# The expert stage's token row in PSUM throughout, its v rows summed half by VectorE and half by TensorE, and the trunk run as blocks 0, 1, and 2 with 3

## The diff under test

The groups become (0), (1) and (2, 3), so that the trunk's weights are loaded three times. The token row and the high half of the sum stay in PSUM for the whole run. Each v row's low 512 columns now go to TensorE and its high 512 to VectorE, and TensorE takes its half after VectorE has taken the other. ScalarE builds 16 diagonals for a head instead of 8. The trunk keeps 4 rotating PSUM banks instead of 5 and one more, and the weight ring 3 slots instead of 4. Some scratch buffers are laid over others to fit.

```diff
@@ -28,7 +28,7 @@
 
 SEQ, D = 512, 1024
 NBLK = SEQ // P
-GROUPS = ((0, 1), (2, 3))
+GROUPS = ((0,), (1,), (2, 3))
 GMAX = max(len(g) for g in GROUPS)
 DC = D // P
 H, NOPE, ROPE, VD = 8, 64, 32, 64
@@ -40,21 +40,21 @@
 XH, XD = 4, 256
 PH, KEYS, TOPK = 8, 128, 16
 CW = 256
-W_SLOTS = 4
+W_SLOTS = 3
+MEM_FIRST = 1 if len(GROUPS[0]) == 1 else 2
 ROWS = 12
 UNROLL = 3
-BANKS = 5
+BANKS = 4
+TOKEN_BANK = 4
 SUM_BANK = 6
 HEAD_STEPS = 2 * TOPK + 1
-DVE_PICKS = [k for k in range(TOPK) if k % 2 == 0]
-PE_PICKS = [k for k in range(TOPK) if k not in DVE_PICKS]
-DVE_ROWS = TOPK + len(DVE_PICKS)
-PE_ROWS = len(PE_PICKS)
+HALF = D // 2
+DIAGS = 8
 PE_LAG = 5
 EARLY = 8
 FINAL_FROM = NBLK * PH - 2
 LAG = 2
-SCRATCH = 3840
+SCRATCH = 1920
 EPS = 1e-6
 NEG = -1e30
 LOW = -3.0e38
@@ -112,7 +112,7 @@
     for g in range(len(GROUPS)):
         out += [(g, "in", c) for c in range(3)]
         memory = [(g, kind, h) for h in range(XH) for kind in ("xk", "xv")] if g == 0 else []
-        out += memory[:1] + [(g, "uq", 0), (g, "uq", 1), (g, "ukv", 0)] + memory[1:]
+        out += memory[:MEM_FIRST] + [(g, "uq", 0), (g, "uq", 1), (g, "ukv", 0)] + memory[MEM_FIRST:]
         for h in range(RH):
             out += [(g, "qk", h), (g, "vg", h)]
         out += [(g, "o", c) for c in range(4)]
...
@@ -221,8 +221,8 @@
 
     nb = len(GROUPS[g])
     kinds = (["mp"] * 3 + (["pre"] * 2 + ["mla"] * H) * nb + ["ret"] * (RH * nb) + ["gap"] * 3 + ["add"] * 4
-             + ["gap"] + ["x"] * (XH * nb) + ["gap"] + ["add"] * 4 + ["gap"] * 2 + ["choose"] * (4 * PH))
-    return kinds + ["late"] * PH if g == len(GROUPS) - 1 else kinds
+             + ["gap"] + ["x"] * (XH * nb) + ["gap"] + ["add"] * 4 + ["gap"] * 2 + ["choose"] * ((nb + 2) * PH))
+    return kinds + ["late"] * (PH * (nb - 1)) if g == len(GROUPS) - 1 else kinds
 
 
 def step_plan():
@@ -231,7 +231,10 @@
 
 
 
-    places = [[(g, i, SHARES[kind]) for i, kind in enumerate(places_of(g))] for g in range(len(GROUPS))]
+    def share(g, kind):
+        return SHARES[kind] * (len(GROUPS[g]) / 2 if kind in ("mp", "add") else 1)
+
+    places = [[(g, i, share(g, kind)) for i, kind in enumerate(places_of(g))] for g in range(len(GROUPS))]
     starts = [places_of(g).index("choose") + 3 for g in range(len(GROUPS))]
     plan = {(g, i): range(0) for of_group in places for g, i, _ in of_group}
     for g, blocks in enumerate(GROUPS):
@@ -256,10 +259,17 @@
 
 
     last = len(GROUPS) - 1
-    out = {(g + 1, i): (h, GROUPS[g][1]) for g in range(last) for h, i in enumerate(LATE)}
+    out = {(g + 1, i): (h, GROUPS[g][1]) for g in range(last) if len(GROUPS[g]) == 2 for h, i in enumerate(LATE)}
     first = places_of(last).index("late")
-    out.update({(last, first + h): (h, GROUPS[last][1]) for h in range(PH)})
+    out.update({(last, first + j * PH + h): (h, b) for j, b in enumerate(GROUPS[last][1:]) for h in range(PH)})
     return out
+
+
+def key_slot(h, b):
+
+    blocks = next(g for g in GROUPS if b in g)
+    j = b - blocks[0]
+    return 1 + h + PH * (j - 1) if j else 0
 
 
 class Signal:
@@ -295,13 +305,13 @@
 
         psum = ctx.enter_context(nc.psum_tensor("psum", [P, 8, 512], F32))
         banks = [psum[:, k, :] for k in range(8)]
-        t_psum = psum[:, 0:2, :].rearrange("p a b -> p (a b)")
-        h_psum = psum[:, 2:4, :].rearrange("p a b -> p (a b)")
+        t_psum = psum[:, TOKEN_BANK:TOKEN_BANK + 2, :].rearrange("p a b -> p (a b)")
+        low_sum = banks[SUM_BANK]
+        high_sum = banks[SUM_BANK + 1]
 
 
         cst = sb("cst", [P, CONST_W])
         h_sb = sb("h_sb", [P, NBLK, D])
-        t_cur = sb("t_cur", [P, D])
         g_rows = sb("g_rows", [P, D])
         g_cols = sb("g_cols", [P, len(GAINS), DC])
         w_ring = sb("w_ring", [P, W_SLOTS, DC * CW])
...
@@ -354,32 +364,33 @@
                                 **dict(zip(names, shape)))
 
 
-        mp = cut(GMAX, QR + KVR + ROPE)
-        lora_t = cut(5, P)
+        mp = mix[:, :, D - (QR + KVR + ROPE):]
+        lora_t = probs[:, 1:3, :].rearrange("p a b -> p (a b)")[:, 0:5 * P].rearrange("p (c n) -> p c n", c=5)
         k_cat = cut(H, QK)
         q_cat = cut(H, QK)
 
-        q_t = scratch[:, GMAX * (QR + KVR + ROPE):][:, 0:H * P].rearrange("p (h n) -> p h n", h=H)
+        q_t = scratch[:, 0:H * P].rearrange("p (h n) -> p h n", h=H)
 
         rot_a, rot_b = probs_t[:, 0, 0:256], probs_t[:, 1, 0:256]
         kpe = sb("kpe", [P, ROPE])
 
         at[0] = 0
         ret_in = cut(3, 4 * RD)
-        ret_qk = cut(3, 2 * RD)
-        ret_qk_t = cut(2, 2 * RD)
-        ret_s = cut(2, RD)
-        ret_kz = cut(2, RD)
         ret_gate = cut(3, RD)
-        ret_e = cut(RD)
+        flat = probs[:, :, :].rearrange("p a b -> p (a b)")
+        ret_qk = flat[:, 0:6 * RD].rearrange("p (a b) -> p a b", a=3)
+        ret_s = flat[:, 6 * RD:8 * RD].rearrange("p (a b) -> p a b", a=2)
+        ret_kz = flat[:, 8 * RD:10 * RD].rearrange("p (a b) -> p a b", a=2)
+        ret_e = flat[:, 10 * RD:11 * RD]
+        ret_qk_t = probs_t[:, :, 256:512]
 
         at[0] = 0
         xq_t = cut(2, 2, GMAX * P)
-        rest = cut(2, KEYS)
-        square = cut(D)
-
-        key_s = sb("key_s", [P, 1 + PH, 2, TOPK])
-        key_i = sb("key_i", [P, 1 + PH, 2, TOPK], U32)
+        rest = probs_t[:, 0, 0:2 * KEYS].rearrange("p (a b) -> p a b", a=2)
+        square = flat[:, 0:D]
+
+        key_s = sb("key_s", [P, 1 + PH * (GMAX - 1), 2, TOPK])
+        key_i = sb("key_i", [P, 1 + PH * (GMAX - 1), 2, TOPK], U32)
         hit = sb("hit", [P, 2, TOPK, TOPK])
         cand = hit[:, 0, :, :]
         best = sb("best", [P, TOPK])
...
@@ -461,13 +473,17 @@
 
         @block.tensor
         def _(pe):
+            held = []
+
             def open_tile(name, long_lived=False):
 
+                k = turn[0] % BANKS
+                if k in held:
+                    turn[0] += 1
+                    k = turn[0] % BANKS
+                turn[0] += 1
                 if long_lived:
-                    k = BANKS
-                else:
-                    k = turn[0] % BANKS
-                    turn[0] += 1
+                    held.append(k)
                 if uses[k]:
                     pe.wait_ge(bank_free[k], uses[k])
                 uses[k] += 1
@@ -477,16 +493,13 @@
             def expert_step(head, step, start=False, stop=False):
 
                 k = step - TOPK - 1
-                if k not in PE_PICKS:
+                if k < 0:
                     return
-                nth_pick = PE_PICKS.index(k)
                 s = head.slot(TOPK + k)
-                pe.wait_ge(diag_ready, head.times(PE_ROWS, nth_pick + 1))
-                pe.wait_ge(row_in[s], head.landed(TOPK + k))
-                for i in range(2):
-                    ins = pe.matmul(banks[SUM_BANK + i][:, :], diag[:, nth_pick, :],
-                                    rows[:, s, i * 512:(i + 1) * 512], start=start, stop=stop)
-                ins.then_inc(pe_used, 1)
+                pe.wait_ge(diag_ready, head.times(TOPK, k + 1))
+                pe.wait_ge(high_summed, head.times(TOPK, k + 1))
+                pe.matmul(low_sum[:, :], diag[:, k % DIAGS, :], rows[:, s, 0:HALF], start=start, stop=stop)\
+                    .then_inc(low_summed, 1)
 
             place = [0]
             later = []
...
@@ -903,15 +918,14 @@
 
                 k = step - TOPK - 1
                 if step == TOPK:
-                    act.wait_ge(dve_used, head.times(DVE_ROWS, DVE_ROWS + TOPK))
+                    act.wait_ge(dotted, head.times(TOPK, 2 * TOPK))
                     nc.scalar.activation(acts[:, :], dots[:, :], ACT.Gelu).then_inc(gelu_ready, 1)
                     act.wait_ge(gelu_ready, head.times(1, 1))
                     act.wait_ge(weights_ready, head.times(1, 1))
-                elif k in PE_PICKS:
-                    nth_pick = PE_PICKS.index(k)
-
-                    act.wait_ge(pe_used, head.times(PE_ROWS, nth_pick + 1))
-                    nc.scalar.activation(diag[:, nth_pick, :], ident, ACT.Copy, scale=pick_w[:, k:k + 1])\
+                elif k >= 0:
+
+                    act.wait_ge(low_summed, head.times(TOPK, k + 1 + TOPK - DIAGS))
+                    nc.scalar.activation(diag[:, k % DIAGS, :], ident, ACT.Copy, scale=pick_w[:, k:k + 1])\
                         .then_inc(diag_ready, 1)
 
             place = [0]
...
@@ -1215,31 +1230,29 @@
 
             def expert_step(head, b, step):
 
-                tokens = t_psum if b * PH >= loop_from else t_cur[:, :]
-                sums = h_psum if b * PH >= loop_from else h_sb[:, b, :]
                 if step < TOPK:
                     s = head.slot(step)
                     dve.wait_ge(row_in[s], head.landed(step))
-                    nc.vector.tensor_tensor_reduce(out=rows[:, s, :], in0=rows[:, s, :], in1=tokens, scale=1.0,
+                    nc.vector.tensor_tensor_reduce(out=rows[:, s, :], in0=rows[:, s, :], in1=t_psum, scale=1.0,
```

(81 more changed lines are left out.)

## What the kernel has to compute

```python
h = x                                             # (1, 512, 1024)
a = rmsnorm(h, g_mix);   h = h + hybrid_mixer(a)  # 8 causal latent-attention heads and 4 retention heads, then w_o
a = rmsnorm(h, g_xattn); h = h + memory_cross_attention(a, rmsnorm(mem, g_mem))   # 4 heads, 256 memory rows
a = rmsnorm(h, g_ffn);   h = h + peer_ffn(a)
out = rmsnorm(h, g_final)

def peer_ffn(a):                                  # PEER_HEADS 8, PEER_TOPK 16
    q = (t @ w_pq).reshape(T, PEER_HEADS, 2, PEER_DKEY // 2)
    s = jnp.einsum('thpd,pkd->thpk', q, sub_keys)
    top_s, top_i = lax.top_k(s, PEER_TOPK)        # 16 of 128 keys, twice
    cand = top_s[:, :, 0, :, None] + top_s[:, :, 1, None, :]
    best_s, best_c = lax.top_k(cand.reshape(T, PEER_HEADS, PEER_TOPK * PEER_TOPK), PEER_TOPK)
    expert = i1 * PEER_KEYS + i2                  # i1, i2: the keys of the chosen pairs
    gate = jax.nn.softmax(best_s, axis=-1)
    # per block of 128 tokens, eb the chosen experts, gb their gates:
    u = u_experts[eb]
    act = jax.nn.gelu(jnp.einsum('thkd,td->thk', u, tb), approximate=False)
    return jnp.einsum('thk,thkd->td', gb * act, v_experts[eb])
```

## Baseline

| what | value |
|---|---|
| measured time, median of 3 | 2036.86 us |
| the profiled execution's own time, and its span | 2026.03 us, 2023.8 us |
| VectorE (DVE) busy | 1421.1 us, 70% of the span |
| TensorE (PE) busy, its weight loads (PEld) | 1253.7 us (62%), 815.3 us (40%) |
| GpSimd (POOL) busy, 1024 gathers and 32 copies | 1176.9 us, 58% |
| ScalarE (ACT) busy | 372.9 us, 18% |
| DMA | 621.92 MB, of which 536.94 MB in the gathers and 84.06 MB in the hardware queue |

### One profiled run, no edit

The page is one execution under the profiler, slowest core; times in us unless marked ns, Lnnn a source line. Parts: engine busy times, 40 slices in busy tenths (PEclk is TensorE's granted clock), DMA queues, the critical chain, the costliest instruction groups (busy, mean ns, idle before and its releaser), DMA issues. The chain is left out here.

```text
span 2023.8 us, 17789 instructions
## 1 busy us (share of the span) xinstructions
PE 1253.7 (62%) x4342; PEld 815.3 (40%) x4342; DVE 1421.1 (70%) x3046; ACT 372.9 (18%) x916; POOL 1176.9 (58%) x1092
## 2 busy tenths in 40 slices
PE   7899889665437576887767776555544334334443
PEld 6588777533224243655544554333321111111111
DVE  1213412699898997777666768888898998776676
ACT  4421122111112233121112212011011110001101
POOL 0000000377566777765767776777777777777774
PEclk9899899877768787988878888787776667777777
DMA  6232333699889889989999999999999999999997
GB/s 225 85 125 85 113 106 107 222 352 344 281 286 321 302 329 384 351 319 361 355 370 340 384 364 377 336 345 328 335 336 341 331 318 393 410 408 401 393 415 313
DMA packets 165981, 621.92 MB, mean 307 GB/s; under 512 B 23184, under 2 KB 23440, under 8 KB 156944
## 3 DMA queue, kind: packets, MB, share of 16 engines
q0 software_dynamic: 147456, 536.94, 70.9%
q1 hardware_dynamic: 18448, 84.06, 11.2%
HBM read 618.83 MB, written 2.10 MB: 307 GB/s over the span
## 5 line engine op out<-in xcount | busy, mean ns | idle before, releaser
L487 PE MATMUL psum<-rows,diag 128*128 128x512 f32 x1024 | 550.2, 688 | 573.7 <-ACT diag L914 382.5
L1561 POOL DMA_INDIRECT rows<-in_u_experts,stage_u x512 | 583.7, 1140 | 224.2 <-issue 134.1
L1561 POOL DMA_INDIRECT rows<-in_v_experts,stage_v x512 | 571.0, 1115 | 215.5 <-issue 134.5
L487 PEld LDWEIGHTS psum<-rows,diag 128*128 128x128 f32 x1024 | 216.2, 222 | 873.2 <-issue 395.3
L1223 DVE CUSTOM_DVE_ANT_0 rows<-rows,t_cur 128x1024 f32<-128x1024 f32 x384 | 451.8, 1224 | 53.3 <-DMA rows<-in_u_experts,stage_u 48.9
L1240 DVE SCALAR_TENSOR_TENSOR h_sb<-rows,pick_w,h_sb 128x1024 f32<-128x1024 f32 x192 | 246.8, 1286 | 57.2 <-DMA rows<-in_v_experts,stage_v 50.9
L1554 POOL COPY stage_u<-expert 128x16 uint32 (+1 forms) x32 | 11.7, 366 | 388.5 <-DVE expert L1334 388.4
L565 PE MATMUL psum<-a_t,w_ring 128*128 128x256 f32 x768 | 173.1, 385 | 8.9 <-DVE a_t L1187 4.8
L1223 DVE CUSTOM_DVE_ANT_0 rows<-rows,psum 128x1024 f32<-128x1024 f32 x128 | 154.5, 1220 | 15.1 <-DMA rows<-in_u_experts,stage_u 12.2
L565 PEld LDWEIGHTS psum<-a_t,w_ring 128*128 128x128 f32 x768 | 147.8, 193 | 34.0 <-issue 14.1
L551 PE MATMUL psum<-w_ring,a_t 128*128 128x256 f32 (+1 forms) x704 | 151.1, 376 | 3.6 <-DVE a_t L1187 3.3
(11 more groups left out here) (151 smaller groups left out, 1264.0 us busy)
## 6 DMA issues: line engine op xcount, KB each, us to landing
w_ring<-in_w SPq DMA_DIRECT2D x70, 1024.0 KB, 6.9
rows<-in_u_experts,stage_u POOLq DMA_INDIRECT x512, 6.2
rows<-in_v_experts,stage_v POOLq DMA_INDIRECT x512, 6.2
w_ring<-in_w SPq DMA_DIRECT2D x4, 576.0 KB, 5.1
h_sb<-in_x SPq DMA_DIRECT2D x4, 512.0 KB, 5.8
out<-h_sb SPq DMA_DIRECT2D x4, 512.0 KB, 5.6
w_ring<-in_w SPq DMA_DIRECT2D x2, 640.0 KB, 9.4
rows<-in_mem SPq DMA_DIRECT2D x2, 512.0 KB, 14.3
```

The lines of the kernel that those rows point to most:

```text
L487: ins = pe.matmul(banks[SUM_BANK + i][:, :], diag[:, nth_pick, :], rows[:, s, i * 512:(i + 1) * 512], start=start, stop=stop)
L1561: nc.gpsimd.indirect_dma_start(rows[:, s, :], None, table[0], bass.IndirectOffsetOnAxis(ap=stage[:, k:k + 1], axis=0)).then_inc(row_in[s], 16)
```

## Expected

The prediction took the 1024 gathers on GpSimd to bound the kernel from the first one on. Stages 245 + 430 + 560 + 370 + 333 = 1938, plus 10 for gap and new waits; predicted 1950 us, range 1880 to 2030.

## Timing with the edit

Slower: a run takes 2.1% more time than it did.

The changed kernel takes 2076.35 us (median of 4, 2072.84 to 2080.85) against 2036.18 us for the kernel before on the same chip: ratio 1.0213, 95% interval 1.0182 to 1.0245. The forecast was 1950 us.

The account below looks back on a forecast made before the run.

Parts of the forecast that it names:

- bound by the gathers from the first one on: Whole kernel after its first gather: 1024 gathers bound it; choosing reached at about 245 us, 135 us earlier.
- The strongest way to a slower kernel: Both trunk stages stretched by third weight load (85 us), three ring slots, TensorE's waits: about 2070 us; slower, chance 0.11.
- Early stages should come near 1.3 us per gather.: Stages before the loop: VectorE's SBUF operand slows GpSimd's gathers, 1.17 us against 0.94; without it, near the loop's 1.3.
- VectorE's sum stays level.: VectorE's expert sum: 16 half rows of some 0.68 us cost the same as 8 of 1.286 us.
- start 245: Start up to the choosing for block 0: 245 us, 135 us earlier, with about half the trunk work ahead.
- block 0's stage 430: Block 0's experts under block 1's trunk: 256 gathers plus 34 MB of weights at 408 GB/s, 411 us, say 430.
- block 1's 560: Block 1's experts under the trunk of 2 and 3: 370 us trunk and 137 experts on TensorE, imperfect overlap, 560.
- block 2's 370: Choosing of (2, 3) with block 2's experts: VectorE busy 178 of 200 us, so 400 falls only to 370.
- block 3's 333: Final loop with block 3's experts: keeps its 333 us.

## Review

### Why the prediction was wrong

A block's stage, below, is the time from the writing of its token row to the writing of the next block's, and for block 3 to the end.

**The main cause.** The kernel was forecast to gain because its gathers would start earlier, on the view that it is bound by the gathers from the first one on. That step failed: only in block 3's loop does their pace alone set the time. While a trunk pass runs, under the experts of blocks 0 and 1, the pass sets most of it, and in block 2's stage VectorE is busy 375 of 410 us in the changed kernel. The new groups put one block's trunk more behind the first gather and leave block 1's 8 heads alone to cover the pass over blocks 2 and 3. With the groups (0, 1) and (2, 3) put back alone the kernel took 2026.65 us, 0.9987 of before, where the full change is at 1.0213. With the v rows split by picks, regrouping took the ratio from 0.9795 to 1.0129. There the start came 126 us sooner, and blocks 0's and 1's stages grew by 40 and 150 us. TensorE's work ahead of the first token row fell by 125 us and its work in those two stages rose by 141.

**That it is the pass and not the bytes.** The strongest way to a slower kernel was named as about 2070 us, from the third load of the weights, fewer ring slots and TensorE's wait for VectorE. The size came out right by luck, since its reasons were mostly not what cost the time: the third pass costs by the work that it moves behind the first gather. With the gathers bringing half their bytes (237 MB less), block 1's stage went from 581 to 575 us. With TensorE no longer waiting for VectorE on each row, the ratio was 1.0203, unchanged. The three ring slots cost nothing with the old groups, since the kernel with them and with the token row in PSUM took 0.9795 of before; in the changed kernel TensorE's products waited 13.1 us in all for weights, and its weight loads 15.5. With the expert arithmetic cut to a quarter of its columns, the stage still took 519 us: a pass over two blocks, TensorE and VectorE in their program order. The pass by itself wasn't timed, since that run kept all the experts' instructions. Whether its length is TensorE's instructions or the hand-overs to VectorE and ScalarE stays open.

**"Early stages should come near 1.3 us per gather."** The sign of the cause was right: with the token row in PSUM a gather took 0.99 us on GpSimd instead of 1.13, and with VectorE's sums there too, 0.945. The step from this to time failed. With the token row in PSUM alone (and the smaller buffers that come with it) GpSimd was busy 148 us less, the span fell by 41, and its waits for free slots rose from 122 to 273 us. The quicker gathers were worth 2% (ratio 0.9795), which the regrouping and the split of the rows used up and more. The Trainium skill, "SBUF — State Buffer", section "SBUF: two separate sides", says that a VectorE instruction with two SBUF inputs and a GpSimd instruction that reads SBUF lock each other out of a shared port pair. The three means above agree with it in direction; how far a gather counts as such an instruction no run here shows.

**"VectorE's sum stays level."** VectorE's 16 half rows were to cost what its 8 whole rows did. A half row was put at 0.68 us and took 0.756, so that 16 of them cost 12.1 us for a head against 10.3 for 8 whole rows of 1.287, 58 us over the run (387.0 against 329.3). The forecast gave block 2's stage, where VectorE is busy 91% of the time, 370 us instead of 400; it took 410.3. With whole rows on VectorE again (even picks there, odd ones on TensorE) it took 392.5, and with VectorE's half narrowed to 384 columns (0.623 us) 395.1. So the quicker gathers did help there, and the split took it back. Over the whole kernel the split costs 0.8% with the new groups (1.0213 against 1.0129) and 2.0% with the old ones (0.9987 against 0.9795).

**The sum.** Forecast and measured: start 245 and 262, block 0's stage 430 and 485, block 1's 560 and 581, block 2's 370 and 410, block 3's 333 and 338. The misses add up to 137 us, all to one side. The largest is block 0's stage: I priced it by bytes at 408 GB/s, and halving the gathers' bytes took only 18 us off it, while thinning the expert arithmetic took 52. Block 1's stage was near by luck: it was priced by 370 us of TensorE's trunk work and 137 of its expert work, 507 in all, and TensorE was busy 441 of the 581 us, so that some 140 us were gaps. The number should still have warned me: 560 us for 8 heads, where the kernel before spends 443, already eats most of the 135 us of earlier start.

### What to carry to other kernels

Starting a stream of gathers earlier pays only if the stream is what sets the time afterwards. Check it by the gathers' pace stage by stage: in the kernel before, 256 gathers in the stages of 449 and 443 us are 1.7 us each, where the instruction took 1.17 us and the gap to the next 0.30, so something else set part of the pace. Nor does GpSimd's own part come back in full when it shrinks: 148 us less of it gave 41. When work is moved out of a part where it is alone, add it to the part that receives it, and see how much other work is left there to cover it. And a buffer that two in-order engines must both release is given back only when the later one reaches it in its program, while splitting an operation by columns pays its fixed part twice.

### What the runs showed of the hardware

- The final loop took 338 us at a DMA share of 0.99, and 337 us with half the bytes (share 0.71), and again 337 with VectorE busy 106 us instead of 261. Neither a busy share near one nor 400 GB/s meant that bytes bounded it: GpSimd issues a gather in 0.94 us with 0.30 between two, 256 times 1.24 is 317 us, and the rows of the changed kernel's loop below leave only 26 us of waits for slots. So that pace sets it, by what is left; a quicker issue wasn't tried. The Trainium skill, "SBUF — State Buffer", section "A bandwidth-pool intuition that's wrong (but worth ruling out)", calls HBM almost always the end-to-end bottleneck; here the measurement says otherwise, and it decides.

```profile
POOL rows L1567 <- issue: 59.8, 189, 2.1
POOL rows L1567 <- DVE dots L1236: 13.9, 24, 3.5
POOL rows L1567 <- PE psum L501: 12.5, 29, 0.9
```

- VectorE's scalar_tensor_tensor on the rows took 1.287, 0.756, 0.623 and 0.355 us for 1024, 512, 384 and 128 columns: 1.04 ns for a column and some 0.22 us for each instruction (0.756 less 512 times 1.04 ns).
- One block to a pass doesn't halve TensorE's time: 768 products with one block's columns kept it busy 100.5 us, 0.131 each, and 384 with two blocks' 85.2 us, 0.222 each, a saving of 41%. The two kinds ran in different stages, with granted clocks between 0.80 and 0.92 on the mean.

```profile
L578 PE MATMUL psum<-a_t,w_ring 128*128 128x128 f32 x768 | 100.5, 294 | 34.5 <-ACT scratch L884 20.7 <-DVE key_i L1308 9.3 <-DVE a_t L1202 4.5
L578 PE MATMUL psum<-a_t,w_ring 128*128 128x256 f32 x384 | 85.2, 380 | 1.7 <-ACT probs L1110 1.5 <-DVE a_t L1202 0.2
```

These are two groups of the changed kernel's lines, kept apart by shape.
